# A fused attention and mixture-of-experts block on one core: linear attention's first two states and two weight low parts are taken behind the last scan, and the rows of the first expert are placed by halves around the last tile's routing

### What does this kernel compute?

```python
u = rms_norm(h, attn_norm_g[l])
proj = u @ w_in[l]
...
sb = stick_breaking_attention(sq, sk, sv)        # 8 heads of 64: scores, sigmoid, scan, values
sb = rms_norm(sb, sb_out_norm_g[l]).reshape(B, T, SB_WIDTH)
...
def step(S, inp):                                # gated linear attention, chunks of 64 tokens
    qi, ki, vi, gi = inp
    lcum = jnp.cumsum(gi.astype(jnp.float32), axis=1)
    total = lcum[:, -1]
    k_dec = ki.astype(jnp.float32) * jnp.exp(total[:, None] - lcum)
    S = jnp.exp(total)[..., None] * S + jnp.einsum('bchk,bchv->bhkv', k_dec, vi.astype(jnp.float32))
    o = jnp.einsum('bchk,bhkv->bchv', qi.astype(jnp.float32), S)
    return S, o
...
h = h + jnp.concatenate([sb, go], axis=-1) @ w_out[l]
v = rms_norm(h, ffn_norm_g[l])
h = h + hierarchical_moe(v, ...)                 # top-1 of 4 groups, top-2 of 8 experts of it
...
def expert_block(args):                          # blocks of 128 rows, sorted by expert
    xb, e = args
    return (jax.nn.silu(xb @ w_gate[e]) * (xb @ w_up[e])) @ w_down[e]
```

### What was edited?

In the attention pipeline, the two states' products go to different columns of one PSUM bank, so that the second waits only for the first product and not for the first state. `next_state(0)` and `next_state(1)` move behind DVE's last step. `wo_low(2)` and `wo_low(3)` move out of the pipeline, behind `sb_low(0)` and `go_low(0)` of the first tile; `wo_high(3)` goes one step later, and `read_states(0)` and `go_square(0)` two steps and one step later.

At the end of the W_out tiles, the one-hot rows of tile 6 and the loaded rows are added by halves of four k-slices (banks 0 and 1 in place of 2 and 3): half 0 of tile 6 before the last `turn_h`, half 1 of the loaded rows between `turn_h` and `route`, the rest behind `route`. The last tile's rows follow by halves with `count` between them, and `x_high`, `x_low` and `gate_up` start on half 0 by itself. `low_piece(2)` moves behind `x_low(0)`, and `high(5)` behind `x_high(0)`.

```diff
--- before.py
+++ after.py
...
@@ -324,7 +325,7 @@
         Z_SPLIT = {1: 1}
         for b in range(2, FILL_UNITS // 2):
             Z_SPLIT[b] = fill_end[2 * b - 3]
-        WO_SPLIT = {FILL_LAST + d: n for n, d in enumerate((2, 3, 5, 6))}
+        WO_SPLIT = {FILL_LAST + d: n for n, d in enumerate((2, 3, 5, 7))}
         WO_SLOT = (1, 2, 1, 2)
 
         def win_view(tile, m):
@@ -889,19 +890,21 @@
 
             def keys_values(t, c):
                 n = 2 * t + c
-                kv_bank = bank[7 if t else 6]
+                kv_bank, col0 = (bank[7], 0) if t else (bank[6], 256 * c)
                 if c == 0:
                     pe.wait_ge(gv_loaded[t % 2], 16 * (t // 2 + 1))
                     if t <= 1:
                         pe.wait_ge(o_out, TILES - 1 + t)
-                if n:
+                if t:
                     pe.wait_ge(g_state, n)
+                elif c:
+                    pe.wait_ge(g_kv, 1)
                 if c == 0 and t >= 4:
                     pe.wait_ge(dest_ready, 2 * (t - 3))
                 tok = slice(CHUNK * c, CHUNK * c + CHUNK)
                 for p in range(2):
                     for h in range(2):
-                        last = mm(kv_bank[64 * h:64 * h + 64, GLA_V * p:GLA_V * (p + 1)],
+                        last = mm(kv_bank[64 * h:64 * h + 64, col0 + GLA_V * p:col0 + GLA_V * (p + 1)],
                                   k_dec[tok, t, P * p + 64 * h:P * p + 64 * h + 64],
                                   gv_in[t % 2][tok, GLA_V * (2 * p + h):GLA_V * (2 * p + h + 1)], start=True, stop=True)
                 last.then_inc(g_kv, 1)
@@ -922,7 +925,7 @@
                 for c in range(2):
                     read_state(t, c)
 
-            GLA_EARLY = {NZ - 4: lambda: keys_values(0, 0), NZ - 3: lambda: keys_values(0, 1), NZ - 1: lambda: read_states(0)}
+            GLA_EARLY = {NZ - 4: lambda: keys_values(0, 0), NZ - 3: lambda: keys_values(0, 1), NZ + 1: lambda: read_states(0)}
 
             pe.wait_ge(fixed, 2)
             for n in range(NZ + 3):
@@ -1039,47 +1042,58 @@
             def d_slices(rows):
                 return rows[:, :].rearrange("p (d k) -> p k d", k=KT)
 
-            def first_rows():
+            def first_rows(half, start):
                 pe.wait_ge(rows_in, 16)
-                for k in range(KT):
-                    mm(bank[2 + k // 4][:, P * (k % 4):P * (k % 4 + 1)], d_slices(xb)[:, k, :], ident[:, :],
-                       start=k % 4 == 0, stop=True, skip_group_check=True)
-
-            def add_rows(t):
+                for k in range(4 * half, 4 * half + 4):
+                    mm(bank[half][:, P * (k % 4):P * (k % 4 + 1)], d_slices(xb)[:, k, :], ident[:, :],
+                       start=start and k % 4 == 0, stop=True, skip_group_check=True)
+
+            def add_rows(t, half, start=False):
                 pe.wait_ge(hot_ready, t - (TILES - 2) + 1)
                 pe.wait_ge(v_ready, t + 1)
-                for k in range(KT):
-                    last = mm(bank[2 + k // 4][:, P * (k % 4):P * (k % 4 + 1)], d_slices(v_row[t % 2])[:, k, :], hot[t % 2][:, :],
-                              start=False, stop=True, skip_group_check=True)
+                for k in range(4 * half, 4 * half + 4):
+                    last = mm(bank[half][:, P * (k % 4):P * (k % 4 + 1)], d_slices(v_row[t % 2])[:, k, :], hot[t % 2][:, :],
+                              start=start and k % 4 == 0, stop=True, skip_group_check=True)
                 return last
 
+            pe.wait_ge(h_ready, TILES - 1)
+            add_rows(TILES - 2, 0, start=True)
             turn_h(TILES - 1)
+            first_rows(1, True)
             route(TILES - 1)
-            first_rows()
-            add_rows(TILES - 2)
+            first_rows(0, False)
+            add_rows(TILES - 2, 1)
             rank_tile(TILES - 1)
-            add_rows(TILES - 1).then_inc(x_turned, 1)
+            add_rows(TILES - 1, 0).then_inc(first_half, 1)
             count()
+            add_rows(TILES - 1, 1).then_inc(x_turned, 1)
 
             def turn_rows(i):
                 pe.wait_ge(rows_in, 16 * (i + 1))
                 rows = xb[:, :].rearrange("p (d k) -> p k d", k=KT)
                 for k in range(KT):
-                    last = nc.tensor.transpose(bank[2 + k // 4][:, P * (k % 4):P * (k % 4 + 1)], rows[:, k, :], ident[:, :])
+                    last = nc.tensor.transpose(bank[k // 4][:, P * (k % 4):P * (k % 4 + 1)], rows[:, k, :], ident[:, :])
                 last.then_inc(x_turned, 1)
 
             def gate_up(i, m0):
 
                 count, slot0 = m0
-                pe.wait_ge(xh_ready, i + 1)
-                pe.wait_ge(xl_ready, i + 1)
+                whole = not (isinstance(i, int) and i == 0)
+                if whole:
+                    pe.wait_ge(xh_ready, i + 1)
+                    pe.wait_ge(xl_ready, i + 1)
+                else:
+                    pe.wait_ge(first_half, 3)
                 for j in range(4):
+                    if j == 1 and not whole:
+                        pe.wait_ge(xh_ready, 1)
+                        pe.wait_ge(xl_ready, 1)
                     pe.wait_ge(ew_l_ready, count + j + 1)
                     wh = ew_h[(slot0 + j) % SPLIT][:, :].rearrange("p (k n) -> p k n", n=FF)
                     wl = ew_l[(slot0 + j) % SPLIT][:, :].rearrange("p (k n) -> p k n", n=FF)
                     for kk in range(4):
                         k = 4 * (j % 2) + kk
-                        last = three(bank[j // 2][:, :], xb_h[:, k, :], xb_l[:, k, :], wh[:, kk, :], wl[:, kk, :],
+                        last = three(bank[2 + j // 2][:, :], xb_h[:, k, :], xb_l[:, k, :], wh[:, kk, :], wl[:, kk, :],
                                      start=k == 0, stop=k == KT - 1)
                     last.then_inc(ew_used, 1)
 
@@ -1351,8 +1365,8 @@
                     act.wait_ge(o_mean, TILES - 1)
                     link(A(o_rs[:, 0:TILES - 1, :], o_ms[:, 0:TILES - 1, :], ACT.Ln, bias=eps_col[:, :]))
                     A(o_rs[:, 0:TILES - 1, :], o_rs[:, 0:TILES - 1, :], ACT.Exp, scale=-0.5).then_inc(sb_rstd, 1)
+                if n == NZ + 1:
                     go_square(0)
-                if n == NZ + 1:
                     go_rstd(0)
 
 
@@ -1426,14 +1440,17 @@
 
 
             def x_high(i):
+                if isinstance(i, int) and i == 0:
+                    act.wait_ge(first_half, 1)
+                    A(xb_h[:, 0:4, :], bank[0][:, :].rearrange("p (k n) -> p k n", n=P), ACT.Copy).then_inc(first_half, 1)
                 act.wait_ge(x_turned, i + 1)
-                for b in range(2):
-                    last = A(xb_h[:, 4 * b:4 * b + 4, :], bank[2 + b][:, :].rearrange("p (k n) -> p k n", n=P), ACT.Copy)
+                for b in range(1 if isinstance(i, int) and i == 0 else 0, 2):
+                    last = A(xb_h[:, 4 * b:4 * b + 4, :], bank[b][:, :].rearrange("p (k n) -> p k n", n=P), ACT.Copy)
                 last.then_inc(xh_ready, 1)
 
             def silu_of(i):
                 act.wait_ge(gate_or_up(i, 2)[0], gate_or_up(i, 2)[1])
-                A(silu[:, :], bank[0][:, :], ACT.Silu).then_inc(silu_done, 1)
+                A(silu[:, :], bank[2][:, :], ACT.Silu).then_inc(silu_done, 1)
 
             def gate_or_up(i, j):
 
@@ -1468,9 +1485,9 @@
             for m in (2, 3):
                 high(m, m, raw_slot(m), raw_count(m), guard=False)
             route_exp(TILES - 1)
-            for j in range(2):
-                high(4 + j, 4 + j, raw_slot(4 + j), raw_count(4 + j), guard=False)
+            high(4, 4, raw_slot(4), raw_count(4), guard=False)
             x_high(0)
+            high(5, 5, raw_slot(5), raw_count(5), guard=False)
             act.wait_ge(control_ready, 1)
             blocks = act.value_load(control[0:1, 0:1], min_val=0, max_val=MAX_BLOCKS - 1 - EXPERTS) + EXPERTS
             for j in range(2, 4):
@@ -1632,7 +1649,7 @@
                         r, col = slice(64 * h, 64 * h + 64), slice(GLA_V * h, GLA_V * (h + 1))
                         last = V.scalar_tensor_tensor(out=state[n % 3][r, p, col], in0=state[(n - 1) % 3][r, p, col],
                                                       scalar=gstat[r, t, 2 * p + c:2 * p + c + 1],
-                                                      in1=kv_bank[r, GLA_V * p:GLA_V * (p + 1)], op0=MUL, op1=ADD)
+                                                      in1=kv_bank[r, col0 + GLA_V * p:col0 + GLA_V * (p + 1)], op0=MUL, op1=ADD)
                 last.then_inc(g_state, 1)
 
             dve.wait_ge(unit_done, UNITS)
@@ -1663,10 +1680,11 @@
                         if g:
                             dve.wait_ge(gate_stored, 16 * g)
                         V.tensor_tensor(gate_out[:, :], bank[7], gate_sig[:, :], MUL).then_inc(gate_ready, 1)
-                if n in WO_SPLIT:
+                if WO_SPLIT.get(n, 2) < 2:
                     wo_low(WO_SPLIT[n])
-                if NZ - 3 <= n < NZ - 1:
-                    next_state(n - (NZ - 3))
```

(19 more changed lines are left out.)

### What did one profiled run look like?

One profiled execution on the slowest core, in us unless ns is written; L12 is line 12 of the kernel. 1 busy time (PEld: TensorE's weight loads), 2 busy tenths in 40 slices (PEclk: granted clock), 3 DMA queues, 4 the chain that ended last, 5 costly groups with the idle time before them and its releaser, 6 DMA issues.

```text
span 1265.1 us, 17671 instructions
## 1 busy us (share of the span) xinstructions
PE 1183.9 (94%) x6172; PEld 970.1 (77%) x6172; DVE 871.3 (69%) x991; ACT 735.4 (58%) x894; POOL 283.5 (22%) x250
## 2 busy tenths in 40 slices
PE   4999999999999969999978999999999999999993
PEld 3898777877777757777877888888888878888882
DVE  5821212267556695777668899989888889898980
ACT  4542222266444574222346888888777788888870
POOL 3400000010000002133232233434344432222210
PEclk9999999999999999999978999999999999999997
DMA  7146433020000132375669899999999999999961
GB/s 257 42 150 228 140 157 110 1 66 11 26 9 22 42 121 92 109 250 206 251 221 387 293 380 384 376 368 381 367 377 371 381 371 381 378 378 389 377 244 16
DMA packets 67829, 288.14 MB, mean 228 GB/s; under 512 B 13008, under 2 KB 20193, under 8 KB 43202
## 3 DMA queue, kind: packets, MB, share of 16 engines
q1 hardware_dynamic: 51538, 238.30, 49.6%
q0 software_dynamic: 10864, 30.29, 8.8%
q10 hardware_dynamic: 5376, 18.88, 3.9%
HBM read 242.79 MB, written 48.25 MB: 230 GB/s over the span
## 4 chain that ended last, share of the span: by engine, by line
PE 72%; DMA 10%; DVE 8%; ACT 4%; issue 4%; POOL 1%; SPq 0%; POOLq 0%; ACTq 0%; DVEq 0%
PE banks L741 19%; PE banks L743 18%; PE banks L742 18%; DMA raw<-in_expert_w_up 8%; PE banks L884 4%; PE banks L848 3%; DVE ew_l L1532 2%; PE banks L865 2%; ACT ew_h L1363 2%; DVE tails L1653 1%; PE banks L1068 1%; PE banks L980 1%; DMA raw<-in_expert_w_down 1%; PE banks L904 1%; DMA x_in<-in_x 1%
## 5 line engine op out<-in xcount | busy, mean ns | idle before, releaser
L1532 DVE TENSOR_TENSOR ew_l<-raw,ew_h 128x2048 fp32r<-128x2048 f32 x192 | 438.1, 2290 | 62.1 <-ACT ew_h L1363 59.2
L1363 ACT ACTIVATE ew_h<-raw 128x2048 fp32r<-128x2048 f32 x192 | 368.2, 1921 | 116.2 <-PE banks L743 57.1
L741 PE MATMUL banks<-ew_h,xb_h 128*128 128x512 f32 x512 | 204.8, 400 | 11.3 <-issue 6.8
L743 PE MATMUL banks<-ew_h,xb_l 128*128 128x512 f32 x512 | 201.5, 394 | 0.0
L742 PE MATMUL banks<-ew_l,xb_h 128*128 128x512 f32 x512 | 201.4, 393 | 0.0
L1653 DVE TENSOR_TENSOR_SCAN tails<-tails 128x512 f32<-128x512 f32 (+3 forms) x96 | 94.0, 1021 | 67.0 <-ACT tails L1329 66.7
L741 PE MATMUL banks<-win_h,u_h 128*128 128x512 f32 (+1 forms) x320 | 123.0, 384 | 0.1
L741 PEld LDWEIGHTS banks<-ew_h,xb_h 128*128 128x128 f32 x512 | 97.6, 191 | 32.8 <-issue 13.2
L742 PE MATMUL banks<-win_l,u_h 128*128 128x512 f32 (+1 forms) x320 | 119.7, 374 | 0.0
L743 PE MATMUL banks<-win_h,u_l 128*128 128x512 f32 (+1 forms) x320 | 119.5, 373 | 0.0
L743 PEld LDWEIGHTS banks<-ew_h,xb_l 128*128 128x128 f32 x512 | 97.4, 190 | 21.0
(11 more groups left out here) (241 smaller groups left out, 2013.6 us busy)
## 6 DMA issues: line engine op xcount, KB each, us to landing
raw<-in_expert_w_gate SPq DMA_DIRECT2D x64, 1024.0 KB
raw<-in_expert_w_up SPq DMA_DIRECT2D x64, 1024.0 KB, 8.8
raw<-in_expert_w_down SPq DMA_DIRECT2D x64, 1024.0 KB
rows_dram<-zero_rows ACTq DMA_DIRECT2D x8, 2048.0 KB, 7.7
win_raw<-in_w_in SPq DMA_DIRECT2D x16, 512.0 KB, 5.3
x_in<-in_x SPq DMA_DIRECT2D x8, 512.0 KB, 10.2
raw<-in_w_out SPq DMA_DIRECT2D x4, 1024.0 KB, 4.9
h_row<-in_x SPq DMA_DIRECT2D x8, 512.0 KB, 6.6
```

Source lines behind the costliest of these rows:

```text
L741: mm(ps, lh, rh, start=start, stop=False)
L743: return mm(ps, ll, rh, start=False, stop=stop)
L1363: A(ew_h[slot % SPLIT][:, :], raw[raw_slot][:, :], ACT.Copy).then_inc(ew_h_ready, 1)
L1532: return V.tensor_tensor(dst, src, high.bitcast(fp32), SUB)
```

### What were the times without the change?

| what | value |
|---|---|
| time, median of 3 runs | 1262.77 us (1262.32 to 1264.21) |
| the profiled execution's own time | 1266.81 us |
| its span | 1265.1 us |
| busy share of the span | PE 94%, DVE 69%, ACT 58%, POOL 22% |
| last product of the last scan step (DVE L1658) | 488.15 to 489.37 us |
| low part of the first mixed tile (DVE L1532, mix_l) | 495.65 to 496.34 us |
| first W_out matmul on PE | 497.28 us |
| one-hot matrix of the last tile (DVE L1769) | 651.89 to 652.18 us |
| first expert matmul on PE | 658.97 us |
| low pieces 4 to 6 of the experts (DVE L1532) | 664.52 to 671.21 us |
| first matmul of the second expert block | 678.54 us |

### Faster or slower?

The edit saved 0.57% of the run time.

The changed kernel took 1258.28 us (median of 6 runs, 1255.09 to 1259.53) beside 1264.61 us of the kernel before in the same rounds (6 runs, 1262.32 to 1266.87): ratio 0.9943, with a 95% interval of 0.9928 to 0.9958, so 7.2 us less (0.0057 of 1264.61) with an interval of 5.3 to 9.1 us. The profiled execution took 1258.56 us, its span is 1256.7 us.

The account below looks back on a forecast made before the run. Bounds: the end of the attention pipeline, where PE waits for the first state, and the last tile's routing behind placement rows. 1262.8 - 5.5 - 4.5, about 1252.8 us; predicted 1253 us, range 1247 to 1258.5.

Parts of the forecast that it names:

- The placement around the last routing: Last tile's routing: half of PE's 3.85 and 3.83 us of placement moves into idle time; about 4.5 us gained.
- as was thought possible: Last tile's routing: placement moved into PE's idle time may also keep the clock up; no size given.
- The bound on this gain: Routing: first expert matmul some 8 us earlier, but DVE's second low piece sets the second block's start; about 4.5 us counted.
- The gain carries through the expert loop: Expert loop: held by transfers (DMA share 1.01) whose early issues hang on DVE's low pieces; the earlier start reaches the end.
- The way to the last scan: End of attention pipeline: idle 4.60 us, two low parts and two states leave the path; 12.4 us shorter, 11.5 us kept.
- The mechanism: Attention pipeline: PE's 10.30 us wait for the first state goes, so scores come sooner and DVE's 4.60 us idle goes.
- the net gain of 5.5 us for this half: Attention pipeline and first W_out tile: 11.5 us kept, less 4.9 us given back and about 1 us of clock.
- forecast 4.9 us and about 1 us: First W_out tile: moved low parts ahead of the third state give back 4.9 us; PE's stall and clock about 1 us.

Follow-up runs that it names:

- a second comparison: The changed kernel again, unaltered, beside the kernel before, in the rounds of the filled-wait run: 1257.46 us beside 1264.30 us, ratio 0.9935.

### Why was the prediction right in direction, and which of its terms was wrong?

The kernel became 7.2 us faster (5.3 to 9.1), and 8.2 us in a second comparison; about 10 us had been forecast (1262.8 to 1252.8). The main cause of the gain is the placement of the first expert's rows: with that half of the change alone the kernel took 1258.35 us beside 1265.90 us, ratio 0.9942, as much as with all of it. The other half, the states and low parts of the attention pipeline, adds 2.1 us by the traces, where 5.5 us had been forecast. The forecast range was 1247 to 1258.5 us; 1258.28 us lies at its upper end.

- **The placement around the last routing (forecast 4.5 us).** From the last add of h to the first weight load of the expert loop the two traced executions with the old placement took 70.81 and 68.75 us, and the five with the new one 64.1 to 65.0 us, 64.6 us in the mean: 5.2 us between the means. Part of that is the clock: the two old ones had 0.83 and 0.88 in this stretch, the five new ones 0.87, and against the one at 0.88 the gain is 4.2 us. The reason is the one that was given. PE ran 3.85 and 3.83 us of placement between the router and the ranking of the last tile; with half of it in front of the router, PE is at the ranking 10.05 us behind the last add of h in place of 15.46 us. Some 3.8 us of these 5.4 us are placement that no longer stands in between, and 1.9 us are the router, whose matmuls ran at a clock of 0.99 in place of 0.50 (1.71 us in place of 3.63 us), as was thought possible; the router itself starts 0.3 us later. The bound on this gain was named rightly too: the first expert matmul came 7.8 us earlier by the same measure (15.2 against 23.0 us), but DVE's row of low pieces handed on only 5.2 us to the low part of the second block's rows. When the first expert's matmuls were made to wait for all rows again, they came 2.9 us later, the second block's rows only 1.1 us later, and the kernel took 1258.64 us, ratio 0.9945: the early ranking is the cause, the start on half of the rows an extra of about 1 us.
- **The gain carries through the expert loop.** Held: from the loop's first load to the end of the span it took 556.6 to 559.2 us in all traced executions, with no trend with the start. That the transfers hold the loop is not shown by this: at a transfer share of 1.01 PE was busy 97.92 of 100 us there too.
- **The way to the last scan (forecast 12.4 us shorter, 11.5 us of it kept).** The mechanism was right, and so is the size where the clock stays up: taking PE's wait for the first state away made the stretch to the last product 12.2 us shorter in three executions (18.2 us against 30.4 us). In two others, the first profiled one among them, it was 9.0 us: the clock fell at about 458 us while PE worked without a pause, the scores took 2.08 us in place of 1.13 us, and DVE, now with no spare work between its scans, stood still for them. Up to the start of the first mixed low part the two executions with the old pipeline took 36.7 and 36.9 us, those with the new one 25.9 us at full clock and 29.1 us where it fell: 10.9 and 7.7 us kept in place of 11.5 us.
- **The step that failed: the net gain of 5.5 us for this half, with too much kept ahead of the first W_out tile (forecast 11.5 us) and too little lost in it (forecast 4.9 us and about 1 us).** In the four executions with both low parts behind the pipeline and the wait not filled, the gain kept was 9.3 us in the mean in place of 11.5 us, as the clock fell in two of them. The loss was 6.6 to 8.0 us, 7.2 us in the mean (24.57 to 25.97 us against 18.01 us). With the two low parts put back between the scans the tile took 18.02 us, so they are its cause. With PE kept busy by unread matmuls in the wait it took 23.09 us: 5.1 us is DVE's work, 1.5 to 2.9 us the lower clock that follows a stop of 5.0 us. From the reference scan to the first add of h the four executions took 50.5 to 55.1 us, 52.7 us in the mean, against 54.8 us with the old pipeline: 2.1 us of gain in place of 5.5 us. Together with 5.2 us of the placement that is 7.3 us, beside the 7.2 us measured; as the four lie 4.6 us apart, that it fits so closely is luck.

What stays open: with the pipeline's half alone the kernel took 1259.67 us beside 1265.90 us, ratio 0.9959, 5.2 us (3.0 to 7.2), which is more than the 2.1 us of the traces. The two halves alone gave 5.2 and 7.3 us, more together than the 7.2 and 8.2 us of the whole, and no run shows why. How often the clock falls in unprofiled runs was not measured by stretch; of the whole run the mean clock is known: the three of 14 executions of the changed kernel that took under 1254 us had 0.982 to 0.984, the other eleven (1255.09 to 1259.81 us) 0.978 to 0.981.

On the clock: behind the stop of 5.0 us the product for the third state took 1.12 us in place of 0.65 us, and the granted clock of the five microseconds from 495 us was 0.66, between its two levels of 1.2 and 2.4 GHz. The Trainium skill, "TensorE: Matmul & The Clock Gate", section "HAM oscillation — how this bites in real kernels", tells of a matmul kernel whose waits let the clock fall, so that each next group of matmuls starts slow; here the trace agrees. With the wait filled by matmuls that nothing reads, the clock of those five microseconds was 1.00.

### What carries over to other kernels?

Work that is moved off one path by an engine that runs in order lands in front of something else on that engine: look who waits for the next instruction behind the new place, before counting the gain. Here two low parts that were needed only for the later slices of a W_out tile were put ahead of a state that PE needed early in it; they cost 5.1 us there, and 4.6 us where they had stood, so by the traces moving them brought nothing. And matmuls that depend on nothing new belong into the gaps ahead of a late decision; moving half of them in front of the router both shortened the way to the ranking by 5.4 us and let the router run at a clock of 0.99 in place of 0.50.

### What did the runs show of the hardware that was not expected?

The same instructions ran with and without a fall of the clock. Five executions share the attention pipeline with the states moved out and both low parts behind it. In two of them the clock fell to 0.50 near 458 us and stayed there for some 7 us, while PE was counted busy, with a pause of 1.72 us just before (to 456.90 us in the first); in three it stayed at 1.00, though the same pause (1.71 to 1.72 us) stands ahead of the same instructions there; no run shows what decides it. The fall cost 3.2 us at the last product. In the kernel with the placement alone the clock fell there too (0.52 from 457 to 464 us) and cost nothing: that kernel still has the low parts between the scans, and its stretch to the last product was 30.39 us, as long as in the kernel before, whose clock was 1.00 up to 469 us. So one profile is not enough to price a stretch whose length hangs on the clock.

Of the two moved low parts, with the same instructions, the first took 2.47 us and the second 3.26 us in all five traces with this order; an operation of POOL on SBUF (1.20 us) starts just before the second. With the low parts between the scans, and no such operation beside them, each took 2.47 or 2.48 us. The Trainium skill, "SBUF — State Buffer", section "Who interferes with whom", says that DVE and GpSimd contend for one shared pair of ports, and that the one that loses waits until the other is done. The 0.79 us fit that, but no run took POOL's operation away from this place.
